# A hybrid S5, retention and MoE layer: five residual buffers rotated across the MoE blocks, PSUM tiles of the retention stage padded to a bank, and three SBUF buffers folded into others

### Which function is being tuned?

```python
# x (8, 4096, 1024) f32; 16 meta tokens in front; one layer
a = rms_norm(h, norm_mix_g)
u, q, k, v, g = split(a @ w_in)              # 256 + 4 * 768 columns
y_ssm = s5_mixer(u, ...)                     # complex diagonal scan over time, gelu, GLU
y_ret = retention_mixer(q, k, v, g)          # 6 heads of 128, chunks of 64, rope, group norm, silu gate
h = h + concat([y_ssm, y_ret]) @ w_out
h = h + hier_moe(rms_norm(h, norm_ffn_g))    # 16 experts of width 256: all computed, weighted by combine
out = rms_norm(h, norm_final_g)[:, 16:]
# hier_moe: top-1 of 4 groups, top-2 of its 4 experts
act = silu(t @ w_gate[e]) * (t @ w_up[e]) * combine[e]
out = sum_e act @ w_down[e]
```

### Which lines change?

Five `h2` buffers instead of four; block b uses those with the numbers (4b + i) mod 5. The bf16 copy of the normalised tile (`tbf`) is written into `actT[1]`, `tc` becomes `ta`, and `sgm` becomes `y2`. In the first stage five PSUM tiles are widened from 1536 bytes to 2048 bytes per partition; the operations on them use the same elements as before.

```diff
-            psB = P.buf("psB", [128, NH, 128], BF16, ps=True)
-            psS = P.buf("psS", [128, 3, 128], F32, ps=True)
-            psO = P.buf("psO", [128, 3, 128], F32, ps=True)
-            psC = P.buf("psC", [128, 3, 128], F32, ps=True)
-            psKV = P.buf("psKV", [128, 3, 128], F32, ps=True)
+            psB = P.buf("psB", [128, 8, 128], BF16, ps=True)
+            psS = P.buf("psS", [128, 4, 128], F32, ps=True)
+            psO = P.buf("psO", [128, 4, 128], F32, ps=True)
+            psC = P.buf("psC", [128, 4, 128], F32, ps=True)
+            psKV = P.buf("psKV", [128, 4, 128], F32, ps=True)
...
-                            P.op("dve", lambda e: e.tensor_tensor(smb[:], psS[:], mask_s[:, h0:h0 + 3, :], ALU.mult), [psS, mask_s], [smb])
+                            P.op("dve", lambda e: e.tensor_tensor(smb[:], psS[:, 0:3, :], mask_s[:, h0:h0 + 3, :], ALU.mult), [psS, mask_s], [smb])
...
-            h2 = [P.buf("h2_%d" % i, [128, D], F32) for i in range(4)]
-            tbf = [P.buf("tbf0", [128, D], BF16)] * 2
+            h2all = [P.buf("h2_%d" % i, [128, D], F32) for i in range(5)]
+            h2 = h2all[0:4]
...
             actT = [P.buf("actT%d" % i, [128, 2, TB], BF16) for i in range(2)]
+            tbfv = actT[1][:].rearrange("p a b -> p (a b)")
...
             ta = P.buf("ta", [128, TS], F32)
-            tc = P.buf("tc", [128, TS], F32)
+            tc = ta
...
-            sgm = [P.buf("sgm%d" % i, [128, TS], F32) for i in range(2)]
+            sgm = y2
...
             for b in range(NB):
                 if b % 2 == 0:
                     P.new_epoch()
+                h2 = [h2all[(4 * b + i) % 5] for i in range(4)]
...
-                    tb2 = tbf[0]
-                    P.op("act", lambda e, hb=hb, li=li, tb2=tb2: e.activation(tb2[:], hb[:], AF.Copy, scale=st2[:, 3, li:li + 1]), [hb, st2], [tb2])
+                    P.op("act", lambda e, hb=hb, li=li: e.activation(tbfv, hb[:], AF.Copy, scale=st2[:, 3, li:li + 1]), [hb, st2], [actT[1]])
...
-                    P.op("pe", tr2, [tb2, ident], [psT2b])
+                    P.op("pe", tr2, [actT[1], ident], [psT2b])
...
-            P.emit(final_waits=h2)
+            P.emit(final_waits=h2all)
```

More of the change, by code:

```diff
@@ L446, in p0 @@
                         P.op("pe", trk, [qk, ident], [psB])
-                        P.op("dve", lambda e: e.tensor_tensor(khat[:], psB[:], bc(kdec_s[:].unsqueeze(2), [128, NH, 128]), ALU.mult), [psB, kdec_s], [khat])
+                        P.op("dve", lambda e: e.tensor_tensor(khat[:], psB[:, 0:NH, :], bc(kdec_s[:].unsqueeze(2), [128, NH, 128]), ALU.mult), [psB, kdec_s], [khat])
                     pcs.append(p0)
@@ L467, in p1 @@
                             P.op("pe", mmC, [qk, Rb], [psC])
-                            P.op("dve", lambda e: e.tensor_tensor(ctmp[:], psC[:], bc(qdec_s[:, h0:h0 + 3].unsqueeze(2), [128, 3, 128]), ALU.mult), [psC, qdec_s], [ctmp])
+                            P.op("dve", lambda e: e.tensor_tensor(ctmp[:], psC[:, 0:3, :], bc(qdec_s[:, h0:h0 + 3].unsqueeze(2), [128, 3, 128]), ALU.mult), [psC, qdec_s], [ctmp])
                         pcs.append(p1)
@@ L486, in p2 @@
                             P.op("pe", mmKV, [khat, vt], [psKV])
-                            P.op("dve", lambda e: e.tensor_tensor(o[:, h0:h0 + 3, :], psO[:], ctmp[:], ALU.add), [psO, ctmp], [o])
+                            P.op("dve", lambda e: e.tensor_tensor(o[:, h0:h0 + 3, :], psO[:, 0:3, :], ctmp[:], ALU.add), [psO, ctmp], [o])
                             for hl in range(3):
@@ L522, in p6 @@
                         P.op("pe", try_, [yr, ident], [psB])
-                        P.op("act", lambda e: e.activation(mixedT[:, 2:8, 128 * t:128 * (t + 1)], psB[:], AF.Copy), [psB], [mxb[t]])
+                        P.op("act", lambda e: e.activation(mixedT[:, 2:8, 128 * t:128 * (t + 1)], psB[:, 0:NH, :], AF.Copy), [psB], [mxb[t]])
                     pcs.append(p6)
@@ L691, in build_nc @@
             P.dma("sp", h2[2][:, 0:160].rearrange("p (c f) -> p c f", c=8), wr.rearrange("(c p) f -> p c f", p=128), writes=[h2[2]])
-            P.op("act", lambda e: e.activation(wr_s[:], h2[2][:, 0:160].rearrange("p (c f) -> p c f", c=8), AF.Copy), [h2[2]], [wr_s])
+            P.op("act", lambda e, hh=h2[2]: e.activation(wr_s[:], hh[:, 0:160].rearrange("p (c f) -> p c f", c=8), AF.Copy), [h2[2]], [wr_s])
             P.dma("sp", br_s[:], br[:, :], writes=[br_s])
@@ L885, in build_nc, with tr2 @@
                     hb = h2[li]
-                    tb2 = tbf[0]
-                    P.op("act", lambda e, hb=hb, li=li, tb2=tb2: e.activation(tb2[:], hb[:], AF.Copy, scale=st2[:, 3, li:li + 1]), [hb, st2], [tb2])
-                    def tr2(e, tb2=tb2):
+                    P.op("act", lambda e, hb=hb, li=li: e.activation(tbfv, hb[:], AF.Copy, scale=st2[:, 3, li:li + 1]), [hb, st2], [actT[1]])
+                    def tr2(e):
                         ins = None
                         for c in range(8):
-                            ins = e.transpose(psT2[:, c, :], tb2[:, c * 128:(c + 1) * 128], ident[:])
+                            ins = e.transpose(psT2[:, c, :], tbfv[:, c * 128:(c + 1) * 128], ident[:])
                         return ins
-                    P.op("pe", tr2, [tb2, ident], [psT2b])
+                    P.op("pe", tr2, [actT[1], ident], [psT2b])
                     def evT(e, li=li):
@@ L950, in down @@
                         P.op("pe", mmd, [at, wd[wi]], [psD])
-                        P.op("dve", lambda e, li=li, ex=ex, psD=psD: e.scalar_tensor_tensor(h2[li][:], psD[:], comb[:, li, ex:ex + 1], h2[li][:], ALU.mult, ALU.add), [psD, comb, h2[li]], [h2[li]])
+                        P.op("dve", lambda e, li=li, ex=ex, psD=psD, hb=h2[li]: e.scalar_tensor_tensor(hb[:], psD[:], comb[:, li, ex:ex + 1], hb[:], ALU.mult, ALU.add), [psD, comb, h2[li]], [h2[li]])
                 prev = None
```

### What did one profiled run look like?

How to read it: one execution, slowest core, us unless ns; L and a number is a source line. 1 busy time by engine, 2 the same in 40 slices (tenths; PEclk the granted TensorE clock), 3 DMA queues, 4 the chain that set the end, 5 groups by cost and what they waited for, 6 DMA issues and landing times.

```text
span 3688.0 us, 46025 instructions; the slowest of 8 cores (3654.2 to 3688.0 us)
## 1 busy us (share of the span) xinstructions
PE 2394.7 (65%) x12570; PEld 1211.0 (33%) x12570; DVE 2210.4 (60%) x3672; ACT 1111.9 (30%) x2193; POOL 1326.1 (36%) x1728
## 2 busy tenths in 40 slices
PE   0255555555655402687687787786886886886975
PEld 0233333333333201333333333333333333333434
DVE  2255555555556586576575675774774774774753
ACT  1244444444444311322322223223124124114221
POOL 0111111111112144572671671770770770761300
PEclk9977776776777655899899898898998998998987
DMA  3433323333323011233133233233232323232446
GB/s 118 134 90 96 89 82 94 89 85 91 87 86 93 6 52 35 83 120 132 65 120 137 77 107 137 82 119 120 97 119 110 107 106 114 106 118 104 148 145 232
DMA packets 162062, 381.21 MB, mean 103 GB/s; under 512 B 18160, under 2 KB 81392, under 8 KB 161552
## 3 DMA queue, kind: packets, MB, share of 16 engines
q1 hardware_dynamic: 152288, 357.15, 29.4%
q10 hardware_dynamic: 9520, 21.11, 1.6%
HBM read 336.25 MB, written 41.94 MB: 103 GB/s over the span
## 4 chain that ended last, share of the span: by engine, by line
PE 30%; POOL 12%; DVE 8%; ACT 6%; issue 6%; DMA 3%; DVEq 0%; POOLq 0%; ACTq 0%; SPq 0%
PE g4psD L948 9%; PE g4psGU L968 8%; PE g4psGU L975 8%; DVE g4h L951 3%; PE g4psD L874 2%; ACT g4tT L899 2%; POOL g4mi L753 2%; DMA g4h<-x 1%; POOL g4td L762 1%; POOL g4mr L750 1%; POOL g4td L764 1%; POOL g4td L765 1%; POOL g4mr L751 1%; POOL g4tc L752 1%; POOL g4ta L749 1%
## 5 line engine op out<-in xcount | busy, mean ns | idle before, releaser
L951 DVE SCALAR_TENSOR_TENSOR g4h<-g4psD,g4comb,g4h 128x1024 f32<-128x1024 f32 x528 | 651.3, 1272 | 69.9 <-PE g4psD L948 67.2
L948 PE MATMUL g4psD<-g4wd,g4actT 128*128 128x512 bf16 x2112 | 567.3, 409 | 177.6 <-DVE g4h L951 174.8
L968 PE MATMUL g4psGU<-g4tT,g4wg 128*128 128x512 bf16 (+1 forms) x2304 | 540.5, 381 | 20.1 <-DMA g4wg<-sc_gate 20.1
L975 PE MATMUL g4psGU<-g4tT,g4wu 128*128 128x512 bf16 (+1 forms) x2304 | 508.5, 365 | 22.6 <-ACT g4sil L979 16.7
L601 POOL TENSOR_TENSOR g3qk<-g3rA,g3rB 128x256 bf16<-128x256 f32 (+1 forms) x204 | 146.2, 717 | 804.5 <-DVE g3rB L600 803.5
L979 ACT ACTIVATE g4sil<-g4psGU 128x512 bf16<-128x512 f32 (+1 forms) x288 | 162.0, 563 | 853.6 <-PE g4psGU L968 827.4
L587 PE MATMUL g3psq<-g3aT,g3Win 128*128 128x256 bf16 (+1 forms) x1904 | 338.5, 340 | 122.8 <-ACT g3qraw L597 104.9
L948 PEld LDWEIGHTS g4psD<-g4wd,g4actT 128*128 128x128 bf16 x2112 | 202.2, 102 | 464.2 <-issue 298.7
L968 PEld LDWEIGHTS g4psGU<-g4tT,g4wg 128*128 128x128 bf16 x2304 | 230.1, 104 | 298.9 <-issue 88.2
L980 DVE TENSOR_TENSOR g4actT<-g4psGU,g4sil 128x512 bf16<-128x512 f32 (+1 forms) x288 | 184.8, 642 | 236.2 <-PE g4psGU L975 186.8
L975 PEld LDWEIGHTS g4psGU<-g4tT,g4wu 128*128 128x128 bf16 x2304 | 219.7, 100 | 268.8 <-issue 29.9
(11 more groups left out here) (217 smaller groups left out, 3740.5 us busy)
## 6 DMA issues: line engine op xcount, KB each, us to landing
g4wg<-sc_gate SPq DMA_DIRECT2D x144, 512.0 KB, 4.5
g4wu<-sc_up SPq DMA_DIRECT2D x144, 512.0 KB, 5.6
g4wd<-sc_down SPq DMA_DIRECT2D x144, 512.0 KB, 3.3
g3cst<-w_gate SPq DMA_DIRECT2D x64, 256.0 KB, 3.8
g3cst<-w_up SPq DMA_DIRECT2D x64, 256.0 KB, 3.3
g3cst<-w_down SPq DMA_DIRECT2D x64, 256.0 KB, 3.2
g3xb<-x SPq DMA_DIRECT2D x31, 512.0 KB, 4.5
g4h<-x SPq DMA_DIRECT2D x31, 512.0 KB, 6.7
```

Of the source, the lines that this page charges most:

```text
L948: ins = e.matmul(psD[:, half * 512:(half + 1) * 512], at[:, f, li * 128:(li + 1) * 128], wd[wi][:, f, half * 512:(half + 1) * 512], start= ...
L951: P.op("dve", lambda e, li=li, ex=ex, psD=psD: e.scalar_tensor_tensor(h2[li][:], psD[:], comb[:, li, ex:ex + 1], h2[li][:], ALU.mult, ALU. ...
L968: ins = e.matmul(pg_[:, 0:n], wg[wi][:, c, f * 128:(f + 1) * 128], tT[:, c, 0:n], start=(c == 0), stop=(c == 7))
L975: ins = e.matmul(pu_[:, 0:n], wu[wi][:, c, f * 128:(f + 1) * 128], tT[:, c, 0:n], start=(c == 0), stop=(c == 7))
```

### What were the times without the change?

| what | value |
|---|---|
| time, median of 2 runs | 3761.81 us (3698.76 and 3824.86) |
| profiled execution's own time | 3689.53 us |
| its span on the slowest core | 3688.0 us (cores 3654.2 to 3688.0) |
| TensorE busy | 2394.7 us (65%) |
| VectorE busy | 2210.4 us (60%) |
| ScalarE busy | 1111.9 us (30%) |
| GpSimd busy | 1326.1 us (36%) |
| HBM traffic | 336.25 MB read, 41.94 MB written |
| mean granted TensorE clock, by core | 0.833 to 0.838 |

### What was expected?

The prediction took block boundaries to be bound by a serial chain, not an engine. Gains of 35 us less 3 us gave net 32 us: about 3662 us from the lower and profiled runs, 3730 from the median; said 3680, range 3635 to 3765.

### Did it help?

New time over old: 0.995, so faster.

| what | before | after |
|---|---|---|
| median of the runs | 3688.8 us (26 runs, lowest 3681.75) | 3667.29 us (27 runs, lowest 3661.64) |
| ratio to the kernel before | | 0.995, 95% interval 0.9933 to 0.9967 |
| span of the profiled execution | 3688.0 us | 3668.9 us |
| TensorE busy | 2394.7 us | 2412.1 us |
| GpSimd's share of the chain that ended last | 12% | 14% |

The ratio leaves out the executions in which one die ran disturbed; both kernels have some, and the two runs known at the prediction held one. The changed kernel is about 18 us shorter (0.5% of 3688.8; 12 to 25 us by the interval).

What follows compares the result with a forecast made beforehand.

Steps and rivals of the forecast that it cites:

- The boundary is a serial chain of stores and loads: At each 512-token block's end, loads wait for stores in the same buffers; VectorE stands 6.96 us, TensorE 10.84 us.
- One projection saved: At block boundaries, the fifth buffer frees the first tile's load: seven times about 4.4 us plus 4.83 us, together 35 us.
- GpSimd has slack: In the scan, waits added by tc in ta total 19 us, nearly all off the path; 3 us taken as loss.
- The strongest way to the slower side: Added GpSimd waits delay S5 scans, TensorE stalls on in-order S5 matmuls in every block, boundary gain lost: 3785 us.
- 0.14 us for the wait: On GpSimd, each added wait costs 0.14 us, from 2.0 us idle in 14 times; 136 times is 19 us.
- The padding and the other two shared buffers do nothing: PSUM padding priced at zero, no bank contention in the psS read; tbf and sgm share buffers whose users already follow.
- The sum: Whole kernel: 35 us boundary gain less 3 us for GpSimd waits, net gain 32 us, 0.9%.

### Why was the prediction near in size and wrong in one term?

The main cause of the outcome: a fifth residual buffer takes 37.5 us off the eight block boundaries (mean of the eight cores; 43 us on the slowest), and folding the scan's scratch buffer `tc` into `ta` takes about 20 us of it back by one more wait in each scan step on GpSimd. With all of the change but that fold the kernel took 0.9887 of the time before; with that fold alone 1.0051; with all of it 0.995.

- **The boundary is a serial chain of stores and loads: right.** It was said that the next block's first load waits for a store in the same buffer, VectorE waits 6.96 us for the load and TensorE 10.84 us for VectorE. With the fifth buffer VectorE's wait before the first add is gone, TensorE's is 3.66 us, and with four buffers and the rest of the change the boundaries were back at 44.6 us (44.2 before). Before, the first store left at 1730.69 us and the load that waited for it could go only at 1734.29, 3.6 us later. The Trainium skill, "DMA: Bandwidth & Descriptors", section "Anatomy of one DMA — SWDGE (gpsimd) path", puts most of the fixed cost of a transfer on that path on the confirmation that its last byte has landed. These stores are issued from ScalarE's queue, and the trace shows the 3.6 us as a whole, not how they divide.
- **One projection saved: right, and near in size.** The forecast was that only the first tile is freed, that the second add stays where the first was, and that one output projection less follows: 4.4 us for each of seven boundaries and 4.83 us for the last, 35 us in all. Over the eight cores it is 4.6 and 5.5 us, 37.5 us in all; the slowest core alone shows 5.5 and 4.9 us, 43.4 us. The second add starts 10.2 us after the start of the final norm, where before the first add started 9.8 us after it, and the last add follows it by 5.9 us, against 10.9 us from the first to the last add before.
- **GpSimd has slack: wrong. This is the step that failed.** The wait from `tc = ta` was bounded at 19 us and entered with 3 us, because GpSimd is idle for long stretches between scan segments. That idle time comes after the work, not inside it. In the middle of a scan segment GpSimd's operations follow each other with hardly a gap, 9.0 to 9.1 us for a step, and a full block has 16 steps, while it has 32 slots of 225.0 / 32 = 7.0 us on average. ScalarE waits for GpSimd before it refills the scan's input, and the experts' SiLU waits behind that copy. So GpSimd sets the pace while a scan runs: one more wait of 0.18 us in 16 steps is 2.9 us of a block, and 2.9 us were measured over the eight cores (3.6 us on the slowest). All of ScalarE's idle time before that copy went from 366 to 387 us; it was 386 us with the fold alone and 366 us with the whole change but the fold. The stretch beside which only a short segment runs lost 0.3 us (0.8 us over the eight cores). In all it cost 19.5 us. That this is so near the bound of 19 us is luck: the bound counted 136 steps at 0.14 us, but 16 of these are in the serial prologue, where VectorE does these operations, 8 are short, and the 112 long ones cost 0.18 us or more. The strongest way to the slower side named the delayed scans, but through TensorE's own S5 matmuls, and as something that would eat all of the gain; the wait is on ScalarE (TensorE's waits right before these matmuls were 26.3 us in all before and 32.5 us after), and it ate half.
- **0.14 us for the wait: a little small.** It was read as the idle time before an operation that waits. Without a wait GpSimd's next operation starts before the last one ends (0.69 us start to start for operations of 0.73 us), so the cost is 0.87 - 0.69 = 0.18 us in the median of the 112 long steps (0.20 us in their mean). The Trainium skill, "GPSIMD Engine Reference", section "2.1 Instruction dispatch", says that an operation on GpSimd does not hold back the next one, and that completion, which a semaphore reports, includes the landing of the writes in SBUF. The trace agrees: the overlap is there without the wait and gone with it.
- **The padding and the other two shared buffers do nothing: right, as far as shown.** The padding alone measured 1.0016 (0.9984 to 1.0048), and the VectorE read of psS stayed at 547 to 559 ns. With padding, rotation and the other two shared buffers, but `tc` on its own, a full block's stretch was 225.4 us over the eight cores, against 225.0 before. The Trainium skill, "PSUM — Partial Sum Buffer", section "PSUM bank collisions raise a hardware error", says that two engines that meet in one bank at a time, in the same group of 32 partitions, lead to an error and are not made to wait; by that, giving each tile its own bank takes no stall away. No run here shows a collision.
- **The sum:** 35 - 3 = 32 us forecast; 37.5 - 19.5 = 18 us over the eight cores, 43 - 23 = 20 us on the slowest, and 18 us (12 to 25) by the times. Nearly all of the miss is the one term: the gain was 2.5 us larger than forecast, the loss 16.5 us. The time named, 3680 us, was put between a sum from the lower and the profiled run (3662) and one from the median of both runs (3730). From the 3688.8 us now known for the kernel before, the same sum gives 3657 us, 10 us under the measured 3667.3; that 3680 lies about as near on the other side is luck.

### What carries over to other kernels?

Judge an engine's slack inside the stretch where the change adds work to it, by the gaps between its operations and by who waits for it (summed over all that a wait is put down to, as the name changes with whatever comes last), and not by its share of the span or its idle time between stretches. When a scratch buffer is folded into another to make room, take one whose reader is long done; the 1 KB saved by folding the buffer of a back-to-back chain cost half of what the room bought, and the changed kernel still fits with it unfolded. At a block boundary where stores and loads share buffers, one spare buffer is enough to hide the first load, and the wait moves to the second. Read such terms over all cores: here the slowest core alone gave 43.4 and 23.2 us for the two sides, the eight cores together 37.5 and 19.5 us.

### What did the runs show of the hardware?

- A wait between two neighbouring GpSimd operations (128x256 f32, 0.73 us each) moves the start of the second from 0.69 to 0.87 us after the start of the first. It is small for each case, and at 112 long scan steps on the path it made 0.5% of the kernel (1.0051 with that wait alone).
- The output projection after the longer wait of TensorE is slower: 16 matmuls took 5.25 us after 3.66 us of idle, and the next 16 took 3.61 us after 1.75 us. The granted clock was 0.50 (1.2 GHz) from 1740 to 1743 us, in the first of the two, and 1.00 (2.4 GHz) from 1747 to 1750.6 us, in the second. So the projection that now starts earlier runs in part at the lower clock, 1 us longer than half of the 8.50 us from which its length was forecast.
